# Attention in blocks of 512 queries: the third bank's sums of a block's first step are issued behind the next step's scores

## The chip, the cores and the metric

The kernel runs on the 8 cores of one Trainium2 chip. Each core works on one batch element of the input with the same program and the same weights; the cores exchange nothing. The time is the device time of the slowest core in microseconds (us). Of an execution that was profiled there is also the span of each core, from its first to its last instruction.

## What is computed

One encoder block, for x of 4096 positions by 1024 channels per core:

```
h = rmsnorm(x, g_mix);  z = h @ w_in            # q, k, v (4 heads) and u
s = q.k * scale - slope * |i - j|;  p = softmax(s)       # two softmaxes a head
a = p[0] - lam * p[1];  o_da = rmsnorm(a @ v, g_subln) * (1 - lambda_init)
o_ft = Re(2-D DFT of u) per group, then a 128 x 128 map
x = x + concat(o_da, o_ft) @ w_out
h = rmsnorm(x, g_ffn);  up = width-3 depthwise conv of (h @ w_up)
x = x + (silu(gate) * val) @ w_down;  y = rmsnorm(x, g_final)
```

Attention is bidirectional: each of the 4 heads takes all 4096 keys for each query, twice (the two components of the differential attention, 64 channels each). The values have 128 channels.

## The kernel before, in words

The program has three stages that follow each other. The first (up to line 524) projects the input and keeps keys, values and u on the core. The second (lines 527 to 832) is attention with the Fourier mixing beside it. The third (from line 837) is the output projection and the MLP. The change is in the second stage alone, in the list of instructions that TensorE (PE) works through, `b_tensor`.

**Blocks and steps.** Attention runs over 32 blocks n of one head h and one group r of 512 queries. A block has 32 steps kt, one for each tile of 128 keys; `steps` counts them through (si, 1024 in all). A step has three parts:

- scores, `qk` (lines 631 to 653): for each of the two components c one matmul of 512 columns (queries from QB, keys from KH) into one half of a pair of PSUM banks, `pa` for even steps and `pb` for odd ones. In the four steps in which the keys lie in the block's own query range (the diagonal, kt from 4r to 4r+3) a component takes two or three matmuls instead of one (lines 647, 649, 650).
- exp, on ScalarE (ACT, line 730): one activation over the 128 x 1024 scores of a step into the buffer `Eb[si % 4]`. It waits for the scores (s_qk) and for the sums that last used its buffer (s_av, four steps earlier).
- sums, `av` (lines 655 to 671): 8 matmuls, idx 0 to 7 (four groups of 128 queries for each component), each with 128 of the exp values as weights and 129 columns moving (the values and a column of ones, which gives the softmax's denominator). They are accumulated in PSUM over the block's 32 steps.

PE runs the scores two steps ahead: at step si it issues the scores of si + 2 (which wait until exp si has read its bank pair), then the sums of si. All of it is in the order in which the program writes it; nothing is reordered by a planner.

**The four banks of sums.** The sums of a block take three banks g = 0, 1, 2, which hold idx 0-2, 3-5 and 6-7. `bank(n, g)` is number (3n + g) % 4 of four banks, so the blocks go round: bank 0 of block n is the spare bank (g = 3) of block n - 1, bank 1 of block n was bank 0 of n - 1, and bank 2 of block n was bank 1 of n - 1. The spare bank is used in between by the small jobs of `uses` (a DFT step "z", its second half "y", the last part "t", or "turn", the transposing of the finished output of the block before).

**Who empties them.** When the last step's sums are done VectorE (DVE) copies the three banks to SBUF (`Oul`, line 822), in the order 0, 1, 2: the first copy waits for idx 2 of step 31, the second for idx 5 (s_avb), the third for the whole step (s_av), and each counts up s_oev. In the next block's step 0 the sums wait in front of idx 0 for the last job of the spare bank (line 665), in front of idx 3 for the first copy, and in front of idx 6 for the second copy (line 667).

Of the kernel before, what the change touches and what calls it, by code (L numbers as in the profile page):

```python
# [17 lines left out]
NT = S_LEN // 128  # L18
# [12 lines left out]
def build_program():  # L31
# [25 lines left out]
    with ExitStack() as st:  # L57
        def sb(name, shape, dt, stack=st):
            return stack.enter_context(nc.sbuf_tensor(name, shape, dt))

        def sem(name):
            return st.enter_context(nc.semaphore(name))
# [28 lines left out]
        with ExitStack() as phab:  # L91
# [7 lines left out]
            VA = VAf[:].rearrange("p (t h v) -> p t h v", h=NH, v=129)  # L99
# [427 lines left out]
            with ExitStack() as ph:  # L527
                NE = 4
                Eb = sb("Eb", [128, NE, 2, 512], BF16, ph)
# [16 lines left out]
                s_qk, s_exp, s_av, s_avb = sem("b_qk"), sem("b_exp"), sem("b_av"), sem("b_avb")  # L546
                s_oev, s_fin = sem("b_oev"), sem("b_fin")
# [7 lines left out]
                def bank(n, g):  # L555
                    b0 = (3 * n + g) % 4 * 512
                    return pq[:, b0:b0 + 512]


                def uses_of(n):  # L560
                    if n == 0:
                        u = [(13, "z", 0), (17, "y", 0), (22, "z", 1), (26, "y", 1)]
                    elif n < 22:
                        u = [(s0, "z", 3 * n - 1 + i) for i, s0 in enumerate((5, 13, 22)) if 3 * n - 1 + i < 64]
                        u += [(s0, "y", 3 * n - 1 + i) for i, s0 in enumerate((9, 16, 26)) if 3 * n - 1 + i < 64]
                    elif n < 30:
                        u = [(s0, "t", 4 * (n - 22) + i) for i, s0 in enumerate((5, 10, 15, 23))]
                    else:
                        u = []
                    if n >= 1:  # L570
                        u.append((19, "turn", n - 1))
                    return sorted(u)

                uses = [uses_of(n) for n in range(len(blocks))]

                def use_evicted(kind, i):
                    return {"z": s_zev, "y": s_yev, "t": s_fev, "turn": s_mix}[kind], i + 1
# [52 lines left out]
                def b_tensor(e):  # L630
                    def qk(si):
                        n, h, r, kt = steps[si]
                        a = kt - 4 * r
                        ps = pa if si % 2 == 0 else pb
                        if kt == 0:
                            e.wait_ge(s_qld[n % 2], 64 * (n // 2 + 1))
                            e.wait_ge(s_qb, 4 * (n + 1))
                        for c in range(2):
                            lhs = KH[h][:, c, kt * 128:(kt + 1) * 128]
                            first = None  # L640
                            if a < 0:
                                ins = first = e.matmul(ps[:, c * 512:(c + 1) * 512], lhsT=lhs, rhs=QB[n % 2][:, c, 0, :], start=True, stop=True)  # L642
                            elif a > 3:
                                ins = first = e.matmul(ps[:, c * 512:(c + 1) * 512], lhsT=lhs, rhs=QB[n % 2][:, c, 1, :], start=True, stop=True)  # L644
                            else:
                                m = (a + 1) * 128
                                first = e.matmul(ps[:, c * 512:c * 512 + m], lhsT=lhs, rhs=QB[n % 2][:, c, 1, 0:m], start=True, stop=False)
                                if a < 3:
                                    e.matmul(ps[:, c * 512 + m:(c + 1) * 512], lhsT=lhs, rhs=QB[n % 2][:, c, 0, m:512], start=False, stop=False)
                                ins = e.matmul(ps[:, c * 512 + m - 128:c * 512 + m], lhsT=ident[:], rhs=Cd[:, h, :], start=False, stop=True)  # L650
                            if c == 0 and si >= 2:
                                first._wait_ge(s_exp, si - 1)
                        ins.then_inc(s_qk, 1)

                    def av(si):
                        n, h, r, kt = steps[si]
                        if si + 2 >= len(steps):
                            e.wait_ge(s_exp, si + 1)
                        for c in range(2):
                            for j in range(4):  # L660
                                idx = c * 4 + j
                                g, k = divmod(idx, 3)
                                if kt == 0 and k == 0 and n >= 1:
                                    if g == 0:
                                        e.wait_ge(*use_evicted(*uses[n - 1][-1][1:]))
                                    else:
                                        e.wait_ge(s_oev, 3 * (n - 1) + g)
                                ins = e.matmul(bank(n, g)[:, k * 129:(k + 1) * 129], lhsT=Eb[:, si % NE, c, j * 128:(j + 1) * 128], rhs=VA[:, kt, h, :], start=(kt == 0 and k == 0), stop=(kt == NT - 1 and idx in (2, 5, 7)))  # L668
                                if kt == NT - 1 and idx in (2, 5):
                                    ins.then_inc(s_avb, 1)  # L670
                        ins.then_inc(s_av, 1)

                    def step_z(n, b):
                        ps = bank(n, 3)
                        for g in range(4):
                            for ri in range(2):
                                ins = e.matmul(ps[ri * 64:(ri + 1) * 64, g * 128:(g + 1) * 128], lhsT=mix[:, 4 + g, b * 64:(b + 1) * 64], rhs=G[:, g, ri * 128:(ri + 1) * 128], start=(g == 0), stop=(g == 3))  # L677
                        ins.then_inc(s_z, 1)

                    def step_y(n, b):  # L680
                        if b == 0:
                            e.wait_ge(s_mbl, 32)
                        e.matmul(bank(n, 3), lhsT=MB[:, b // 32, b % 32, :], rhs=Zb[b % 2][:], start=True, stop=True).then_inc(s_y, 1)  # L683

                    def step_t(n, m):
                        q, g = divmod(m, 4)
                        if g == 0:
                            e.wait_ge(s_y2[q % 2], 32 * (q // 2 + 1))
                        for k in range(YC):
                            ins = e.matmul(bank(n, 3)[:, k * 64:(k + 1) * 64], lhsT=Y2[:, q % 2, k, g * 128:(g + 1) * 128], rhs=T2[:], start=(k == 0), stop=(k == YC - 1))  # L690
                        ins.then_inc(s_f, 1)

                    def turn(m):
                        e.wait_ge(s_on, m + 1)
                        ptv = bank(m + 1, 3).bitcast(BF16)
                        for j in range(4):
                            ins = e.transpose(ptv[:, j * 128:(j + 1) * 128], on_t[:, j, :], ident[:])
                        ins.then_inc(s_tr, 1)
# [4 lines left out]
                    for si, (n, h, r, kt) in enumerate(steps):  # L703
                        if si + 2 < len(steps):
                            qk(si + 2)
                        av(si)
                        for i, (s0, kind, u) in enumerate(uses[n]):
                            if s0 == kt:
                                if i >= 1:
                                    e.wait_ge(*use_evicted(*uses[n][i - 1][1:]))  # L710
                                elif n >= 1:
                                    e.wait_ge(s_oev, 3 * n)
                                if kind == "z":
                                    step_z(n, u)
                                elif kind == "y":
                                    step_y(n, u)
                                elif kind == "t":
                                    step_t(n, u)
                                else:
                                    turn(u)  # L720
# [106 lines left out]
                with nc.Block(no_gpsimd_drain=True) as block:  # L827
                    block.sync(b_sync)
                    block.gpsimd(b_pool)
                    block.tensor(b_tensor)  # L830
                    block.scalar(b_scalar)
                    block.vector(b_vector)
# [5 lines left out]
        with ExitStack() as ph:  # L838
# [34 lines left out]
            for b in range(NB):  # L873
# [3 lines left out]
                for j in range(4):  # L877
                    k = 4 * b + 5 + j
# [309 lines left out]
```

## Time and profile before

| | |
|---|---|
| time, median of 3 runs | 2414.88 us (2376.42, 2414.88, 2457.72) |
| time of the profiled execution | 2369.24 us |
| span of its slowest core (core 5), on which all rows stand | 2367.7 us |
| spans of the 8 cores | 2353.5 to 2367.7 us |
| first exp to end of the last one | 290.6 to 1287.3 us, by the timeline |
| PE busy over the span | 2280.1 us (96%) |
| PE weight loads busy (PEld) | 1586.4 us (67%) |
| ScalarE (ACT) busy | 1521.6 us (64%) |
| VectorE (DVE) busy | 1300.2 us (55%) |
| the 1024 exps, busy together | 969.8 us |

Busy time of an engine is the union of its instructions' records. A matmul's record is longer than the time that it keeps others from starting (the ends are modelled and overlap), so for PE the distance between starts says what a piece of work takes, and a wait can lie inside a group that reads as busy; the weight loads (PEld) show such a wait as idle time. The same holds for ScalarE: an activation starts in the records before the one ahead of it has ended, so its rate is read from the distance between ends.

### The profile page before, as it was taken

How to read it: one execution, taken by the hardware profiler on the slowest of the kernel's cores; microseconds unless marked ns; L12 is line 12 of the kernel's file. 1: busy time of each engine (PE TensorE's matmuls, PEld its weight loads, DVE VectorE, ACT ScalarE, POOL GpSimd, SP SyncE). 2: the span in 40 equal slices, each digit the busy share in tenths (PEclk: the TensorE clock that was granted, in tenths of full speed). 3: DMA queues.
4: the chain of work that ended last, by engine and by line, in shares of the span. 5: the costliest groups of instructions: out<-in, count | busy, mean ns of one | idle time of the engine just before them, and what ended most of it. 6: DMA issues, size and time to landing. Idle time of an engine off the chain costs nothing. (4 is left out here: it accounts for less than half of the span.)

```text
span 2367.7 us, 50066 instructions; the slowest of 8 cores (2353.5 to 2367.7 us)
## 1 busy us (share of the span) xinstructions
PE 2280.1 (96%) x20312; PEld 1586.4 (67%) x20312; DVE 1300.2 (55%) x1949; ACT 1521.6 (64%) x1890; POOL 334.2 (14%) x334
## 2 busy tenths in 40 slices
PE   4899999999999999999998999999999999999998
PEld 2344477777777777777775675858586776858584
DVE  3775324444433334466552675848576675848484
ACT  3443299999999999999997543525253443525252
POOL 2000000000000000000000231313122221313131
PEclk8999999999999999999999999999999999999999
DMA  9455263333223211333320734425243534435251
GB/s 174 118 141 131 69 60 46 48 48 46 41 41 48 42 38 41 71 64 64 69 59 11 240 121 126 155 76 181 87 156 99 160 107 144 133 114 160 62 170 45
DMA packets 201827, 225.30 MB, mean 95 GB/s; under 512 B 135376, under 2 KB 160592, under 8 KB 200144
## 3 DMA queue, kind: packets, MB, share of 16 engines
q1 hardware_dynamic: 150544, 198.51, 29.1%
q0 software_dynamic: 51056, 23.60, 8.3%
q8 instruction: 163, 2.67, 0.5%
q14 instruction: 64, 0.52, 0.1%
HBM read 199.78 MB, written 48.76 MB: 105 GB/s over the span
## 5 line engine op out<-in xcount | busy, mean ns | idle before, releaser
L730 ACT ACTIVATE Eb<-p 128x1024 bf16<-128x1024 f32 x1024 | 969.8, 1036 | 26.9 <-PE p L644 9.9
L668 PEld LDWEIGHTS p<-VA,Eb 128*128 128x128 bf16 x8192 | 546.1, 98 | 229.7 <-issue 10.5
L668 PE MATMUL p<-VA,Eb 128*128 128x129 bf16 x8192 | 641.3, 221 | 5.7 <-issue 1.3
L1043 PE MATMUL p<-mixT,wup 128*128 128x257 bf16 x5632 | 628.2, 275 | 10.2 <-DMA wup<-wup_s 5.8
L1043 PEld LDWEIGHTS p<-mixT,wup 128*128 128x128 bf16 x5632 | 554.0, 98 | 84.7 <-issue 12.2
L1073 ACT ACTIVATE tgv<-p,wcv 128x512 f32<-128x512 f32 x352 | 273.6, 777 | 253.0 <-PE p L1043 253.0
L1126 DVE SCALAR_TENSOR_TENSOR tgv<-p,wcv,tgv 128x512 f32<-128x512 f32 x352 | 263.9, 750 | 92.9 <-ACT tgv L1073 92.9
L1016 PE MATMUL p<-Wdn,aT 128*128 128x512 bf16 x1408 | 308.5, 379 | 0.0
L987 POOL TENSOR_TENSOR aT<-tgv 128x512 bf16<-128x512 f32 x176 | 223.8, 1272 | 423.1 <-DVE tgv L1127 423.1
L1127 DVE SCALAR_TENSOR_TENSOR tgv<-p,wcv,tgv 128x512 f32<-128x512 f32 x352 | 264.3, 751 | 12.5
L1016 PEld LDWEIGHTS p<-Wdn,aT 128*128 128x128 bf16 x1408 | 137.8, 98 | 165.9
L288 PE MATMUL p<-hT,mixT 128*128 128x512 bf16 x768 | 175.9, 387 | 13.8 <-DVE Qst L511 11.9
L628 POOL TENSOR_TENSOR ssb<-ssb,mhalf 128x4 f32<-128x4 f32 x32 | 33.1, 1035 | 943.5 <-DVE ssb L764 943.5
L288 PEld LDWEIGHTS p<-hT,mixT 128*128 128x128 bf16 x768 | 75.8, 99 | 110.6 <-issue 25.0
L644 PE MATMUL p<-QB,KT 128*128 128x512 bf16 x448 | 133.9, 380 | 0.0
L642 PE MATMUL p<-QB,KT 128*128 128x512 bf16 x448 | 133.8, 380 | 0.0
L1067 ACT ACTIVATE junkF<-xA 128x1024 bf16<-128x1024 f32 x20 | 21.1, 1057 | 166.2 <-DVE xA L1110 166.2
L786 DVE CAST Zb<-p 128x512 bf16<-128x512 f32 x64 | 44.3, 692 | 149.4 <-PE p L677 149.3
L822 DVE COPY Oul<-p 128x387 f32<-128x387 f32 (+1 forms) x96 | 43.5, 509 | 139.4 <-PE p L668 139.4
L997 PE MATMUL p<-Wout,mixT 128*128 128x512 bf16 x512 | 118.1, 385 | 1.2 <-PEq L827 1.2
L1086 ACT ACTIVATE tgv<-tgv 128x512 f32<-128x512 f32 x176 | 109.2, 621 | 10.9 <-DVE tgv L1127 10.9
L791 DVE CAST Yb<-p 128x512 bf16<-128x512 f32 x64 | 44.1, 690 | 123.3 <-PE p L683 123.2
(173 smaller groups left out, 1839.2 us busy)
## 6 DMA issues: line engine op xcount, KB each, us to landing
wup<-wup_s SPq DMA_DIRECT2D x176, 512.0 KB, 3.7
xt<-x SPq DMA_DIRECT2D x32, 512.0 KB, 4.0
wup_s<-w_up POOLq DMA_DIRECT2D x16, 704.0 KB, 8.3
xA<-x SPq DMA_DIRECT2D x20, 512.0 KB, 4.5
y<-xA SPq DMA_DIRECT2D x20, 512.0 KB, 2.7
QB<-q_s SPq DMA_DIRECT2D x128, 64.0 KB, 3.0
y_s<-Yb SPq DMA_DIRECT2D x64, 128.0 KB, 1.7
xA<-y_s SPq DMA_DIRECT2D x16, 512.0 KB, 6.7
```

What stands on the lines that cost most here:

```text
L288: ins = e.matmul(pc[:, bank * 512:(bank + 1) * 512], lhsT=win_sb[:, kc // 2, kc % 2, col0:col0 + 128], rhs=hT[hs][:, kc, :], start=(kc == ...
L642: ins = first = e.matmul(ps[:, c * 512:(c + 1) * 512], lhsT=lhs, rhs=QB[n % 2][:, c, 0, :], start=True, stop=True)
L644: ins = first = e.matmul(ps[:, c * 512:(c + 1) * 512], lhsT=lhs, rhs=QB[n % 2][:, c, 1, :], start=True, stop=True)
L668: ins = e.matmul(bank(n, g)[:, k * 129:(k + 1) * 129], lhsT=Eb[:, si % NE, c, j * 128:(j + 1) * 128], rhs=VA[:, kt, h, :], start=(kt == 0 ...
L730: ins = e.activation(out=Eb[:, si % NE, :, :].rearrange("p c n -> p (c n)"), in_=ps[:, 0:1024], func=AF.Exp, scale=0.125)
L987: e.tensor_tensor(out=aT[:, i, :], in0=tgv[n % 2][:, 0, :], in1=tgv[n % 2][:, 1, :], op=ALU.mult).then_inc(s_aT, 1)
L997: ins = e.matmul(pp[:, half * 512:(half + 1) * 512], lhsT=mix[:, kc, k * 128:(k + 1) * 128], rhs=Wout[:, kc, half * 512:(half + 1) * 512], ...
L1016: ins = e.matmul(pp[:, half * 512:(half + 1) * 512], lhsT=aT[:, i, j * 128:(j + 1) * 128], rhs=Wdn[:, i, half * 512:(half + 1) * 512], sta ...
L1043: ins = e.matmul(pp[:, 255 + half * 257:512 + half * 257], lhsT=wup[n % NW][:, gv, kc, :], rhs=mixF[:, kc * MP + col:kc * MP + col + 257], ...
L1073: e.activation(out=tgv[n % 2][:, gv, :], in_=pair("up", 2 * n + gv)[:, 256:768], func=AF.Identity, scale=wcv[:, 1, ch:ch + 1], bias=wcv[:, ...
L1126: e.scalar_tensor_tensor(out=tgv[n % 2][:, gv, :], in0=pp[:, 255:767], scalar=wcv[:, 0, ch:ch + 1], in1=tgv[n % 2][:, gv, :], op0=ALU.mult ...
L1127: e.scalar_tensor_tensor(out=tgv[n % 2][:, gv, :], in0=pp[:, 257:769], scalar=wcv[:, 2, ch:ch + 1], in1=tgv[n % 2][:, gv, :], op0=ALU.mult ...
```

## The change

The sums of a step are issued by bank. In step 0 of each block but the first, the sums of banks 0 and 1 are issued alone (6 matmuls). The two matmuls of bank 2 for step 0 (idx 6 and 7), with their wait for the second copy, are issued in step 1, behind the scores that step 1 issues (those of step 3) and ahead of the sums of step 1. s_av, which frees the exp buffer, is counted by the last matmul of bank 2, so for step 0 it comes after the scores of step 3. The number of matmuls is the same, 8192 sums among them; the other engines' instructions, their order and their waits are unchanged.

```diff
-                    def av(si):
+                    def av(si, banks):
                         n, h, r, kt = steps[si]
                         if si + 2 >= len(steps):
                             e.wait_ge(s_exp, si + 1)
-                        for c in range(2):
-                            for j in range(4):
-                                idx = c * 4 + j
-                                g, k = divmod(idx, 3)
-                                if kt == 0 and k == 0 and n >= 1:
-                                    if g == 0:
-                                        e.wait_ge(*use_evicted(*uses[n - 1][-1][1:]))
-                                    else:
-                                        e.wait_ge(s_oev, 3 * (n - 1) + g)
-                                ins = e.matmul(bank(n, g)[:, k * 129:(k + 1) * 129], lhsT=Eb[:, si % NE, c, j * 128:(j + 1) * 128], rhs=VA[:, kt, h, :], start=(kt == 0 and k == 0), stop=(kt == NT - 1 and idx in (2, 5, 7)))
-                                if kt == NT - 1 and idx in (2, 5):
-                                    ins.then_inc(s_avb, 1)
-                        ins.then_inc(s_av, 1)
+                        for g in banks:
+                            if kt == 0 and n >= 1:
+                                if g > 0:
+                                    e.wait_ge(s_oev, 3 * (n - 1) + g)
+                                elif uses[n - 1]:
+                                    e.wait_ge(*use_evicted(*uses[n - 1][-1][1:]))
+                                else:
+                                    e.wait_ge(s_oev, 3 * (n - 1))
+                            for idx in range(3 * g, min(3 * g + 3, 8)):
+                                c, j = divmod(idx, 4)
+                                ins = e.matmul(bank(n, g)[:, idx % 3 * 129:(idx % 3 + 1) * 129], lhsT=Eb[:, si % NE, c, j * 128:(j + 1) * 128], rhs=VA[:, kt, h, :], start=(kt == 0 and idx % 3 == 0), stop=(kt == NT - 1 and idx in (2, 5, 7)))
+                            if kt == NT - 1 and g < 2:
+                                ins.then_inc(s_avb, 1)
+                            if g == 2:
+                                ins.then_inc(s_av, 1)
 ...
-                        av(si)
+                        if kt == 0 and n >= 1:
+                            av(si, (0, 1))
+                        elif kt == 1 and n >= 1:
+                            av(si - 1, (2,))
+                            av(si, (0, 1, 2))
+                        else:
+                            av(si, (0, 1, 2))
```

On PE, at the start of a block (the place is the start of block 6), the order before is this. L642 are scores, L668 the sums; b_exp is s_exp, b_oev is s_oev (the copies), d_yev is the spare bank's last job.

```order
L668 MATMUL p<-VA,Eb 128x129 x8
L642 MATMUL p<-QB,Wout 128x512 [waits b_exp]
L642 MATMUL p<-QB,Wout 128x512
L668 MATMUL p<-VA,Eb 128x129 [waits d_yev]
L668 MATMUL p<-VA,Eb 128x129 x2
L668 MATMUL p<-VA,Eb 128x129 [waits b_oev]
L668 MATMUL p<-VA,Eb 128x129 x2
L668 MATMUL p<-VA,Eb 128x129 [waits b_oev]
L668 MATMUL p<-VA,Eb 128x129
L642 MATMUL p<-QB,Wout 128x512 [waits b_exp]
L642 MATMUL p<-QB,Wout 128x512
L668 MATMUL p<-VA,Eb 128x129 x8
```

The second wait for a copy stands ahead of the last two sums of step 0, and so ahead of the scores of step 3. Of the changed kernel the same place reads as follows, with the sums at L669.

```order
L669 MATMUL p<-VA,Eb 128x129 x8
L642 MATMUL p<-QB,Wout 128x512 [waits b_exp]
L642 MATMUL p<-QB,Wout 128x512
L669 MATMUL p<-VA,Eb 128x129 [waits d_yev]
L669 MATMUL p<-VA,Eb 128x129 x2
L669 MATMUL p<-VA,Eb 128x129 [waits b_oev]
L669 MATMUL p<-VA,Eb 128x129 x2
L642 MATMUL p<-QB,Wout 128x512 [waits b_exp]
L642 MATMUL p<-QB,Wout 128x512
L669 MATMUL p<-VA,Eb 128x129 [waits b_oev]
L669 MATMUL p<-VA,Eb 128x129 x9
```

The second wait for a copy has moved behind the two scores, and the two sums of step 0 stand with the eight of step 1 in one row of ten.

## Rows read from the trace of the kernel before

**Rows 1.** The cores: span from first to last instruction and mean granted TensorE clock.

```profile
core 3: 2355.0 us, clock 0.992
core 4: 2353.5 us, clock 0.992
core 5: 2367.7 us, clock 0.987
```

**Rows 2.** Windows: busy us (instructions) of each engine, clock, DMA share; attention and two parts.

```profile
core 5: us, PE busy (x) PEld busy (x) DVE busy (x) ACT busy (x) POOL busy (x), PEclk, DMA share, GB/s
288.00:1289.00 1001.00, 992.25 (x11644) 733.18 (x11644) 433.97 (x694) 971.08 (x1026) 60.62 (x60) 1.00 0.30 50
...
400.00:600.00 200.00, 199.19 (x2326) 145.90 (x2324) 81.17 (x142) 193.03 (x204) 14.33 (x12) 1.00 0.32 45
...
1000.00:1200.00 200.00, 199.05 (x2426) 150.59 (x2425) 114.99 (x135) 197.83 (x211) 9.16 (x11) 1.00 0.31 63
```

**Rows 3.** Timeline of PE, start of block 6: start us, us, line, what, count.

```profile
480.57 0.61 PE L642 MATMUL p<-QB,Wout 128*128 128x512 bf16 x2
481.02 0.62 PE L668 MATMUL p<-VA,Eb 128*128 128x129 bf16 x8
481.49 0.61 PE L642 MATMUL p<-QB,Wout 128*128 128x512 bf16 x2
481.93 0.97 PE L668 MATMUL p<-VA,Eb 128*128 128x129 bf16 x8
482.74 0.59 PE L642 MATMUL p<-QB,Wout 128*128 128x512 bf16 x2
483.17 0.62 PE L668 MATMUL p<-VA,Eb 128*128 128x129 bf16 x8
483.63 0.59 PE L642 MATMUL p<-QB,Wout 128*128 128x512 bf16 x2
```

**Rows 4.** Timeline of ACT, same place: exps of steps 0 to 4 of block 6.

```profile
480.39 1.05 ACT L730 ACTIVATE Eb<-p 128x1024 bf16<-128x1024 f32 x1
...
481.29 1.06 ACT L730 ACTIVATE Eb<-p 128x1024 bf16<-128x1024 f32 x1
...
482.20 1.07 ACT L730 ACTIVATE Eb<-p 128x1024 bf16<-128x1024 f32 x1
...
483.37 1.02 ACT L730 ACTIVATE Eb<-p 128x1024 bf16<-128x1024 f32 x1
...
484.29 1.02 ACT L730 ACTIVATE Eb<-p 128x1024 bf16<-128x1024 f32 x1
```

**Rows 5.** Timeline of the weight loads (PEld), same place; [idle before].

```profile
482.60 0.13 PEld L668 LDWEIGHTS p<-VA,Eb 128*128 128x128 bf16 x2 [0.28 <-issue]
```

**Rows 6.** Timeline of DVE, same place: the three copies of block 5's banks.

```profile
481.46 0.56 DVE L822 COPY Oul<-p 128x387 f32<-128x387 f32 x1 [3.40 <-PE p L668]
...
481.94 0.55 DVE L822 COPY Oul<-p 128x387 f32<-128x387 f32 x1
...
482.40 0.41 DVE L822 COPY Oul<-p 128x258 f32<-128x258 f32 x1
```

**Rows 7.** Timeline of PE around job "z" (L677) in step 5 of block 6.

```profile
486.73 0.62 PE L668 MATMUL p<-VA,Eb 128*128 128x129 bf16 x8
487.27 0.41 PE L677 MATMUL p<-G,mixT 128*64 128x128 bf16 x8
487.62 0.61 PE L642 MATMUL p<-QB,Wout 128*128 128x512 bf16 x2
488.06 0.62 PE L668 MATMUL p<-VA,Eb 128*128 128x129 bf16 x8
```

**Rows 8.** Start of block 16 (diagonal steps): ACT's exps of steps 1 to 3.

```profile
796.28 1.02 ACT L730 ACTIVATE Eb<-p 128x1024 bf16<-128x1024 f32 x1
...
797.29 1.02 ACT L730 ACTIVATE Eb<-p 128x1024 bf16<-128x1024 f32 x1
...
798.55 1.02 ACT L730 ACTIVATE Eb<-p 128x1024 bf16<-128x1024 f32 x1 [0.24 <-PE p L650]
```

**Rows 9.** Start of block 16: the weight load behind the wait.

```profile
797.67 0.13 PEld L668 LDWEIGHTS p<-VA,Eb 128*128 128x128 bf16 x2 [0.25 <-issue]
```

**Rows 10.** Windows after attention, columns as in rows 2.

```profile
1287.00:1310.00 23.00, 12.69 (x55) 5.47 (x54) 9.72 (x19) 2.70 (x4) 1.55 (x2) 0.70 0.46 134
1310.00:1330.00 20.00, 14.85 (x96) 8.65 (x95) 10.40 (x13) 9.42 (x13) 2.17 (x4) 0.86 0.95 318
```

## The prediction

> **What bounds the kernel now.** I read the views from coarse to fine. The cores lie within 14.2 us of each other, and the trace is that of the slowest [rows 1]. The windows next: over the attention stage ScalarE is busy 971.08 of 1001 us, PE 992.25, at a granted clock of 1.00 [rows 2]. Two engines are full, so a wait is worth something only if it reaches the one that ends last. A block of 32 steps takes 31.4 us in the earlier part (204 exps in 200 us, 0.980 us each) and 30.3 us in the later part (211 exps) [rows 2].
>
> Then the start of a block on PE. The usual distance from one step's scores to the next is 0.88 to 0.89 us (482.74 to 483.63) where PE waits for nothing, and 0.92 (480.57 to 481.49) where it does [rows 3]. What it waits for in the second case is exp: the exp of step 0 ends at 480.39 + 1.05 = 481.44 [rows 4], and the scores that overwrite its banks start at 481.49, 0.05 later. At the block's start the distance is 1.25 (481.49 to 482.74), and the group of eight sums reads 0.97 where it reads 0.62 elsewhere [rows 3]: 0.35 us of waiting inside the sums of step 0. The weight loads show 0.28 us of it as idle, ahead of the last two [rows 5]. These two wait for the second copy: it ends at 481.94 + 0.55 = 482.49 [rows 6] and the weights behind the wait load at 482.60. The first copy ends at 482.02, and is the cause of the rest of the 0.35, some 0.06.
>
> Last, what exp makes of it. By the distance between ends, exps that wait for nothing follow each other at 0.92 (481.29 + 1.06 = 482.35, then 482.20 + 1.07 = 483.27) [rows 4]. PE needs 0.885 for a plain step and is the faster of the two by 0.03; it falls behind where it has something extra to do, and catches up 0.03 a step. The exp of step 3 ends at 483.37 + 1.02 = 484.39 (the rows' last digit leaves 0.01 open), 1.13 after the one before, and the next again 0.91 to 0.92 later. So of PE's 0.35 us ScalarE loses 0.21, and it does not get that back, since it runs at its own rate before and after. The missing 0.14 is slack: PE may be late by some 0.11 before exp notices, which the loop gives as well: scores start 0.05 after an exp ends and last 0.61 [rows 3], the exp that reads them starts 0.04 later (482.74 + 0.59 = 483.33, 483.37) and lasts 1.02, together 1.72 for two steps, against 2 x 0.917 = 1.83 that two exps need. **Attention is therefore a loop of PE and exp in which every extra piece of PE costs its length less about 0.11, provided that PE had caught up before it**; job z is such a piece (486.73 to 488.06 is 1.33, so 0.45 extra) [rows 7].
>
> **The change, part by part.** It removes the position of one wait: in step 0 PE now needs only the first copy. The six sums of banks 0 and 1 start at 481.93 [rows 3], wait 0.06 for the first copy as now, and have given up PE by about 481.93 + 6 x 0.057 + 0.06 = 482.33 (0.057 is 0.885 less two scores of 0.215 each, by eight). The scores of step 3 wait for the exp of step 1, which ends at 482.35, so they start at 482.40 instead of 482.74. That is where the gain arises, 0.34 us.
>
> It adds nothing, but moves two sums, 2 x 0.057 = 0.11 us, and one wait. The wait is reached at 482.40 + 0.44 = 482.84 (0.44 from scores to sums, 481.49 to 481.93 [rows 3]). The copy ended at 482.49, and its wait was let go by 482.60 + 0.03. So it is met 0.2 us early: **no wait in the new place**. Behind it stand ten sums, 0.57 us, and then the scores of step 4, free to start at 483.41. The exp that they wait for ends at 483.27, 0.05 more is 483.32: they are 0.09 late, inside the 0.11 of slack. The exp of step 3 can then follow at its own rate, and that of step 4 too: scores done at 483.41 + 0.60, exp from 484.05 to 485.07, and the rate of exp itself would have ended it at 483.27 + 2 x 0.917 = 485.10. I take the loss from the moved pair as 0, with 0.11 as its upper bound. By the next job, four steps on, PE has made up 4 x 0.03 and meets z in the same state as now [rows 7]; z, y, t and turn keep their cost.
>
> Also moved is s_av of step 0, which the exp of step 4 waits for. It comes with the second of the ten sums, at about 482.95 and a matmul's length of 0.22 later; that exp starts at 484.0 at the earliest. No cost: 0.8 us of cover. SP and POOL are passed by nothing; DVE's copies start with step 31's sums, which do not change, and the chain of DVE after them has until step 19 (turn).
>
> The sum: there are 31 block starts. At 24 of them exp is the rate before and after, and each gives 0.21 us. At seven of them a diagonal step stands beside the start (blocks 15, 16 and 31 begin with the diagonal; blocks 8, 9, 24 and 25 follow one that ends with it), PE is the slower there and a wait costs in full: at block 16 exps end 1.01 apart and then 1.26 (797.29 and 798.55 with 1.02 each) [rows 8], 0.25, and the weight load waits 0.25 [rows 9]. The sum is 24 x 0.21 + 7 x 0.25 = 5.0 + 1.8 = **6.8 us less**. Bounds: with the moved pair charged in full, 31 x 0.11 less, 3.4 us; with PE's whole 0.35 at every start, 10.9 us. I take the middle since both ends of it were read from exp itself. Nothing after attention moves except earlier by as much: the chain there is PE.
>
> On the rate of exp a rule can be weighed. Rows 4 give 0.917. The Trainium skill, "ScalarE: Activation LUTs", section "What ACT_TABLE_LOAD costs", has an activation with immediate scale and bias at 186 ns + 0.833 ns an element and neighbours overlapping by about 93 ns: 0.946 us for 1024, as an estimate. By that a start would lose 1.13 - 0.946 = 0.18, and the sum would be 24 x 0.18 + 1.8 = 6.1 us. The measured rate decides; the two differ by 0.7 us.
>
> **From its own execution to the median.** The profiled execution took 2369.24 us; with 6.8 less it would be 2362.4. The median of the runs shown is 2414.88, 45.6 above it, and the three lie 81 us apart, twelve times the effect. On the scale of the median I forecast 2414.9 - 6.8 = **2408 us**; the change is -0.3% on either. About 2% is what a measurement of this kernel can tell from no change.
>
> **Rivals.**
>
> A. *The wait is hidden anyway.* ScalarE is busy 97% of the stage and PE's weight loads 73% (733.18 of 1001) [rows 2]; if exp has enough scores in hand, PE's pause costs nothing. For it: the pause shows as no idle time of ScalarE. Against it: the end of exp moves by 0.21 in rows 4. Time: 2369 for the execution, 2415 for the median. The Trainium skill, "Perfetto Trace Analysis", section "Identifying the Most-Contended Engine", would choose it: it takes the engine with the highest occupancy, and for TensorE the share of LDWEIGHTS. By that rule it is 97% against 73%. 10%.
>
> B. *The pair costs what it weighs.* If PE has not caught up at the block's end (a job y in step 26 leaves it five steps x 0.03), the slack is used up, and the moved 0.11 us appears at exp's end in step 4: 31 x (0.21 - 0.11), with the diagonal ones in full 24 x 0.10 + 1.8 = 4.2 us less. Against it: in rows 3 and 4 PE waits for exp right before the start. 2365 and 2411. 10%.
>
> C. *Slower: the clock at the stage's end.* After attention the granted clock is 0.70 of full over 23 us and 0.86 over 20 us, while PE is busy 12.69 and 14.85 us [rows 10]; its levels are 1.2 and 2.4 GHz. How much of the start of the third stage falls into the lower one differs from core to core: the mean clocks 0.992 and 0.987 go with spans of 2353.5 and 2367.7 [rows 1], 14.2 us. The change makes PE arrive 7 us earlier and shifts every later pause against the moments at which the clock changes. If the slowest core draws one such difference more, the result is 2369.2 - 6.8 + 14.2 = 2376.6, or 2422 on the median: slower than before. It decides from 13.6 us more at 1.2 GHz, where work of 6.8 us takes twice its time. For it: the spread exists without any change. Against it: eight cores already draw, and the slowest has drawn badly. 10%, and within it 3% for more than 2% slower, as a whole run may be (2457.72 against 2376.42 with the same kernel).
>
> D. *It doesn't do what it says*, because the second copy comes later than PE in the new place: it would have to be 0.2 us late, and the three copies follow each other back to back [rows 6]. Then the wait only changes place and the result is A's. 2%.
>
> **How the numbers follow.** The forecast has 68%; A, B, C and D 10, 10, 10 and 2. The range must hold both scales: from the profiled execution less the most the change can give, 2369 - 11 = 2358, up to a median whose middle run is a long one. I take 2357 to 2442, the upper end between the highest run less 6.8 (2451) and the median with C (2422). Faster by over 2% would be 48 us, four times the upper bound; only the scatter of runs could show it: 3%. Slower by over 2%: 4% with C's tail. Within 2%: 93%.
>
> **What will show it.** In the profile of the changed kernel: (1) the first group of sums of a block has six matmuls, the scores of step 3 start 0.9 us after those of step 2 instead of 1.25; (2) a group of ten sums reads as 0.57 + 0.17 = 0.74 with no gap in the weight loads; (3) the ends of exps 2 and 3 of a block are 0.92 apart instead of 1.13; (4) a block in the earlier part takes 31.2 instead of 31.4 us, and the stage ends 6 to 7 us sooner counted from its first exp; (5) z costs what it costs now. The forecast is wrong if the group of ten shows a wait, if exp 4 ends late, or if the gain of the stage is under 4 us; and wrong for the whole if the stages after it take longer by as much as attention gives.

## The result, and the profile after

The changed kernel takes 2369.76 us in the median of ten runs (2363.23 to 2480.89); of the kernel before, ten runs have now a median of 2377.14 us (2371.56 to 2457.72). The ratio is **0.9962, 95% interval 0.9948 to 0.9975**: faster by 0.4%, resolved, and far under 2%. The profiled execution took 2363.23 us. In some runs of either kernel the cores of one die (four of the eight) have a lower granted clock (0.93 to 0.98) and run up to 5% longer; the ratio leaves them out, and two of the three runs that the prediction had (2414.88 and 2457.72) are of that kind.

The slowest core is now core 3:

```profile
span 2361.7 us, 50066 instructions; the slowest of 8 cores (2351.7 to 2361.7 us)
PE 2274.5 (96%) x20312; PEld 1585.4 (67%) x20312; DVE 1299.5 (55%) x1949; ACT 1518.4 (64%) x1890; POOL 334.4 (14%) x334
```

PE is busy 5.6 us less with the same number of instructions: the wait inside the sums read as busy. The timeline of PE at the start of block 6 (start us, us, line, what, count) answers to [rows 3]; the sums are L669 now.

```profile
482.86 0.61 PE L642 MATMUL p<-QB,Wout 128*128 128x512 bf16 x2
483.30 0.62 PE L669 MATMUL p<-VA,Eb 128*128 128x129 bf16 x8
483.77 0.61 PE L642 MATMUL p<-QB,Wout 128*128 128x512 bf16 x2
484.22 0.56 PE L669 MATMUL p<-VA,Eb 128*128 128x129 bf16 x6
484.69 0.60 PE L642 MATMUL p<-QB,Wout 128*128 128x512 bf16 x2
485.13 0.73 PE L669 MATMUL p<-VA,Eb 128*128 128x129 bf16 x10
485.70 0.59 PE L642 MATMUL p<-QB,Wout 128*128 128x512 bf16 x2
486.13 0.62 PE L669 MATMUL p<-VA,Eb 128*128 128x129 bf16 x8
486.59 0.59 PE L642 MATMUL p<-QB,Wout 128*128 128x512 bf16 x2
```

Six sums, then the scores of step 3, 0.92 after those of step 2 (1.25 before), then ten sums in one piece. The next distance is 1.01 (ten sums), the one after that 0.89. The weight loads of the ten (PEld, same place; idle time over 0.15 us would stand in brackets) show none, where [rows 5] had 0.28:

```profile
484.92 0.77 PEld L669 LDWEIGHTS p<-VA,Eb 128*128 128x128 bf16 x10
```

ScalarE's exps of steps 0 to 5 of block 6 answer to [rows 4]:

```profile
482.67 1.05 ACT L738 ACTIVATE Eb<-p 128x1024 bf16<-128x1024 f32 x1
...
483.58 1.06 ACT L738 ACTIVATE Eb<-p 128x1024 bf16<-128x1024 f32 x1
...
484.48 1.07 ACT L738 ACTIVATE Eb<-p 128x1024 bf16<-128x1024 f32 x1
...
485.38 1.09 ACT L738 ACTIVATE Eb<-p 128x1024 bf16<-128x1024 f32 x1
...
486.33 1.05 ACT L738 ACTIVATE Eb<-p 128x1024 bf16<-128x1024 f32 x1
...
487.25 1.05 ACT L738 ACTIVATE Eb<-p 128x1024 bf16<-128x1024 f32 x1
```

The ends are at 483.72, 484.64, 485.55, 486.47, 487.38 and 488.30: 0.91 to 0.92 apart all through. The exp of step 3 ended 1.13 after its neighbour before. Here exp no longer notices that a block starts. At block 16, where the diagonal stands at the start, the exps of steps 2 and 3 answer to [rows 8]:

```profile
797.30 1.02 ACT L738 ACTIVATE Eb<-p 128x1024 bf16<-128x1024 f32 x1
...
798.22 1.02 ACT L738 ACTIVATE Eb<-p 128x1024 bf16<-128x1024 f32 x1
```

They are 0.92 apart instead of 1.26. The exp of step 4 ends 0.96 after that of step 3, where undisturbed exps end 0.92 apart: here the moved pair does cost some 0.05.

```profile
799.18 1.02 ACT L738 ACTIVATE Eb<-p 128x1024 bf16<-128x1024 f32 x1
```

Job z costs what it cost: from the sums before it to those after it 488.80 to 490.14, 1.34 us, where [rows 7] have 1.33:

```profile
488.80 0.62 PE L669 MATMUL p<-VA,Eb 128*128 128x129 bf16 x8
489.35 0.41 PE L679 MATMUL p<-G,mixT 128*64 128x128 bf16 x8
489.69 0.61 PE L642 MATMUL p<-QB,Wout 128*128 128x512 bf16 x2
490.14 0.62 PE L669 MATMUL p<-VA,Eb 128*128 128x129 bf16 x8
```

**Attention measured by itself.** What the experiments below tell apart is some 0.1 us a block, and the whole time scatters by several us. In the traces the length of a block (from the end of the exp of step 2 to that of the next block's step 2, worked out from the exps of the eight cores) repeats, from block 2 on, within 0.01 us from core to core (rarely 0.02), and the changed kernel's second profile gives the same lengths as its first. The comparisons below are of these lengths: "attention" is the time from the end of exp 2 of block 2 to the end of the last exp, median of the cores; it holds 30 of the 31 block starts. Before it is 929.66 us, after it 922.90, **6.76 us less**; the 24 starts without a diagonal beside them give 0.21 to 0.22 each, the others 0.26 to 0.29. With the one start outside, 7.0. The time from the last exp to the end is 1076.77 before and 1076.78 after, median of the cores.

Block 0 is left out because it does not repeat. From the end of its exp 2 to that of block 1 it takes between 30.3 and 39.0 us on the 24 cores of the three profiles (one of before, two of after). It is longest where the granted clock of TensorE is below full in it: with a mean of 0.98 to 1.00 over the block it takes 30.3 to 33.9 us, with 0.90 to 0.95 it takes 34.4 to 39.0. Core 5 before is of the first kind (32.2 us), core 3 after of the second (38.8, at 0.90), and the difference is as large as the whole gain. From the first exp to the end of the last one the slowest core takes 996.67 before and 996.28 after, only 0.4 less. The 6.0 us by which the slowest core's span is shorter are 3.2 ahead of the first exp, 0.4 in attention and 2.4 behind it: **that it comes near 6.8 is luck of the two cores**, and the effect itself is seen only from block to block.

### The profile page after: what moved, and what is told of

Its sections match the earlier page's. It is cut to its first block and busy times, and to the rows that moved or that the text cites. A ratio compares the mean times of both kernels' runs of the same rounds, so it can differ in the third digit from the quotient of the medians.

```text
span 2361.7 us, 50066 instructions; the slowest of 8 cores (2351.7 to 2361.7 us)
## 1 busy us (share of the span) xinstructions
PE 2274.5 (96%) x20312; PEld 1585.4 (67%) x20312; DVE 1299.5 (55%) x1949; ACT 1518.4 (64%) x1890; POOL 334.4 (14%) x334
## 5 line engine op out<-in xcount | busy, mean ns | idle before, releaser
L669 PEld LDWEIGHTS p<-VA,Eb 128*128 128x128 bf16 x8192 | 546.6, 98 | 226.0 <-issue 7.4
L669 PE MATMUL p<-VA,Eb 128*128 128x129 bf16 x8192 | 637.4, 221 | 5.7 <-issue 5.4
L642 PE MATMUL p<-QB,KT 128*128 128x512 bf16 x448 | 133.9, 381 | 0.0
L1094 ACT ACTIVATE tgv<-tgv 128x512 f32<-128x512 f32 x176 | 109.1, 620 | 10.9 <-DVE tgv L1135 10.9
```

The costliest lines, as they stand in the source:

```text
L669: ins = e.matmul(bank(n, g)[:, idx % 3 * 129:(idx % 3 + 1) * 129], lhsT=Eb[:, si % NE, c, j * 128:(j + 1) * 128], rhs=VA[:, kt, h, :], sta ...
```

## The experiments

Theory L is the prediction's: a loop of PE and exp in which an extra piece of PE costs its length less about 0.11 us, where PE has caught up before it and catches up behind it. Its rivals: exp alone is the bound (A, as in the prediction), PE alone is (P), the order counts and not the wait (O), waits count and not the work moved (W), something outside attention gained too (M). Each length below stands on one profiled execution of eight cores.

### The same kernel again

> The changed kernel, timed again against the one before. Theory L (the loop of PE and exp: a wait costs its length less about 0.11 us of slack, and the change takes 0.21 us off exp at 24 starts and 0.26 at seven): 6.9 us less in the attention stage and nothing elsewhere, ratio 0.9971. Rival M (there is more than the loop: something after attention also gains, which would explain the 9 us that the first ratio of 0.9962 means): ratio 0.9962 again, and the time from the last exp to the end shorter by 2 us when cores of equal clock are compared.

Measured: 2369.68 us in the median, before 2377.34, ratio 0.9976, interval 0.9958 to 0.9994. Attention is the same to 0.002 us, and the time behind the last exp is 1077.34 us, 0.6 more than in either of the first two profiles. The 2 us that M wants there do not show. But this time, of the same instructions, has medians from 1075.5 to 1079.0 us in the ten profiles of all the runs here, so a single profile could not show 2 us surely; that nothing outside attention gained is likely, and not shown to better than that. The forecast 0.9971 lies inside both intervals. That the first ratio means 9 us is within its own width of 3 us to either side.

### The wait put back, the two sums left where they are

```diff
                         if kt == 0 and n >= 1:
                             av(si, (0, 1))
+                            e.wait_ge(s_oev, 3 * (n - 1) + 2)
                         elif kt == 1 and n >= 1:
```

> The changed kernel, but PE waits for the second copy at the end of step 0, ahead of the scores of step 3, as before; the two sums stay in step 1. Theory L: the whole gain goes, each block from 2 on is 0.21 us longer than in the changed kernel (0.26 to 0.27 beside a diagonal), 6.9 us in all, ratio to before 1.000; PE's distance between the scores of steps 2 and 3 is 1.25 us again. Rival O (it is the order of the matmuls, not the wait, that gains): blocks as long as in the changed kernel, ratio 0.997.

Measured: ratio 0.9992 (0.9978 to 1.0006); attention 929.48 us, 6.57 more than the changed kernel, 0.195 to 0.215 us for a plain block and 0.26 to 0.27 beside a diagonal. PE at the start of block 6, and the weight load behind the wait:

```profile
490.36 0.60 PE L642 MATMUL p<-QB,Wout 128*128 128x512 bf16 x2
490.81 0.56 PE L669 MATMUL p<-VA,Eb 128*128 128x129 bf16 x6
491.50 0.59 PE L642 MATMUL p<-QB,Wout 128*128 128x512 bf16 x2
491.93 0.73 PE L669 MATMUL p<-VA,Eb 128*128 128x129 bf16 x10
...
491.47 0.13 PEld L642 LDWEIGHTS p<-QB,Wout 128*128 128x128 bf16 x2 [0.28 <-ACT Eb L739]
```

The 0.28 us of idle time are back, ahead of the scores of step 3 (the profile names exp as the releaser; the copy is the wait that was added). O falls: the order without the wait's new place gives 0.2 us of the 6.8. One number of the expectation was wrong. I wrote that the distance of the scores would be 1.25 again; it is 1.14, since the two sums, 0.11, are no longer in between, and come in the next step.

### The copy of bank 1 made last, so that the wait is met too early

```diff
-                                    e.wait_ge(s_oev, 3 * (n - 1) + g)
+                                    e.wait_ge(s_oev, 3 * (n - 1) + (1, 3)[g - 1])
 ...
-                        for g in range(3):
+                        for g in (0, 2, 1):
```

> The changed kernel, but VectorE copies the banks in the order 0, 2, 1, so that the copy of bank 1, on which the two moved sums wait, ends 0.41 us later. Theory L: that copy is now met 0.28 us too late in the new place; blocks are 0.19 us longer than in the changed kernel (0.25 at two), 5.8 us in all, ratio to before 0.9995. The two sums of step 0 and the eight of step 1 show a gap in the weight loads of about 0.2 us. Rival A (in the new place a wait is hidden by the scores that are already issued): no change against the changed kernel, ratio 0.997.

Measured: ratio 0.9986 (0.9971 to 1.0001), attention 3.30 us longer than in the changed kernel, 0.10 to 0.12 a plain block. The sign is L's; the size is 3.3 of the 5.8 us expected. DVE (first row), PE and the weight loads at the start of block 6:

```profile
489.41 1.36 DVE L830 COPY Oul<-p 128x387 f32<-128x387 f32 x3 [3.40 <-PE p L669]
...
490.36 0.61 PE L642 MATMUL p<-QB,Wout 128*128 128x512 bf16 x2
490.92 0.73 PE L669 MATMUL p<-VA,Eb 128*128 128x129 bf16 x10
...
490.89 0.58 PEld L669 LDWEIGHTS p<-VA,Eb 128*128 128x128 bf16 x10 [0.42 <-issue]
```

The wait is there: the weight loads of the ten stand idle for 0.42 us ahead of the first (about 0.2 was expected; in the changed kernel they start 0.12 after the loads of the scores, 484.92 against 484.69 + 0.11, and in this one 0.30 later than that). The three copies take 1.36 us together in this order too, and the last ends at 490.77; in [rows 6] the second ended 0.55 + 0.48 = 1.03 after the first one's start. So the swap delays it by 0.33, not by the 0.41 that I took from the small copy's duration: copies overlap by 0.08. The sums start at 490.92 instead of 490.36 + 0.44 = 490.80: 0.12 late, where the expectation has 0.28. Half of the difference is the overlap; the rest is a margin that I had put too low there, 0.13 for the 0.2 of the prediction, and that did not enter the forecast for the blocks. By theory L, PE is then late by 0.12 and the 0.09 of the moved pair, and the slack takes 0.11 of it: 0.10, as measured; this working was made after the run. A falls for the new place: a wait there is not hidden by the scores ahead of it. The margin of the change is what is left: by the rows bank 1's copy may end about 0.2 us later than it does; that 0.33 is too much is measured.

### Both late banks moved to step 1

```diff
-                            av(si, (0, 1))
+                            av(si, (0,))
                         elif kt == 1 and n >= 1:
-                            av(si - 1, (2,))
+                            av(si - 1, (1, 2))
```

> The changed kernel, but bank 1's three sums of step 0 are moved as well: step 0 has three sums, step 1 has thirteen, no wait for a copy is left. Theory L: PE is 0.29 us late in step 1 instead of 0.11, the slack covers 0.11; blocks are 0.17 us longer than in the changed kernel, 5.0 us in all, ratio to before 0.9992: moving more work costs more than the last 0.06 us of waiting gives. Rival W (waits are what counts, moved work is free): as the changed kernel or 0.06 us a block shorter, ratio 0.9963 to 0.997.

Measured: ratio 0.9996 (0.9985 to 1.0008), attention 4.79 us longer than in the changed kernel, 0.16 to 0.17 a block (0.11 in blocks 15 and 16). PE at the start of block 6, and the exps of steps 3 and 4:

```profile
487.36 0.60 PE L642 MATMUL p<-QB,Wout 128*128 128x512 bf16 x2
487.81 0.90 PE L669 MATMUL p<-VA,Eb 128*128 128x129 bf16 x13
488.54 0.59 PE L642 MATMUL p<-QB,Wout 128*128 128x512 bf16 x2
...
488.06 1.08 ACT L738 ACTIVATE Eb<-p 128x1024 bf16<-128x1024 f32 x1
489.17 1.02 ACT L738 ACTIVATE Eb<-p 128x1024 bf16<-128x1024 f32 x1
```

Nothing waits for a copy here, and 4.79 of the 6.76 us are gone, as L had it (5.0): thirteen sums make the distance of the scores 1.18, and exp 4 ends 1.05 to 1.06 after exp 3. W falls. What is moved is free only as far as the slack goes.

### The slack measured: sums issued twice in a quiet step

```diff
                         else:
+                            if kt == 30 and n < NBK - 1:
+                                for idx in range(8):
+                                    c, j = divmod(idx, 4)
+                                    e.matmul(bank(n, idx // 3)[...], lhsT=Eb[...], rhs=VA[:, kt, h, :], start=False, stop=False)
                             av(si, (0, 1, 2))
```

The same with 2 and with 4 in place of 8. These three kernels count some of the sums of step 30 twice, so their output is wrong in that part; they serve for the time of a block alone.

> The changed kernel with two sums issued twice in step 30 of every block but the last (so the output differs there): 0.11 us more of PE work in a place where PE has caught up. Theory L (extra work costs its length less 0.11 us of slack, as long as steps follow in which PE can catch up): blocks 0.00 to 0.03 us longer where no diagonal stands near, 0.06 to 0.14 beside one, 1 us in all in attention. Rival P (in attention PE alone is the bound): every block 0.11 us longer, 3.5 us in all. Rival A (exp alone is the bound): 0.

> The same with four sums issued twice, 0.23 us of PE work. Theory L: blocks 0.11 to 0.14 us longer, 0.20 to 0.25 beside a diagonal, 4.3 us in all. Rival P: every block 0.23 us longer, 7.0 us in all. Rival A: 0.

> The same with all eight sums issued twice, 0.45 us of PE work, as much as job z. Theory L: blocks 0.34 to 0.36 us longer, 0.42 to 0.48 beside a diagonal, 10.9 us in all. Rival P: every block 0.45 us longer, 14.0 us in all. Rival A: 0.

| sums twice | PE work, us | a plain block (2 to 6) longer by | attention longer by | L | P |
|---|---|---|---|---|---|
| 2 | 0.11 | 0.000 | 0.87 | 1 | 3.5 |
| 4 | 0.23 | 0.113 | 4.16 | 4.3 | 7.0 |
| 8 | 0.45 | 0.339 | 10.75 | 10.9 | 14.0 |

The step is there: nothing for 0.11 us, then the whole of what is beyond it. 0.227 - 0.113 = 0.114 and 0.454 - 0.339 = 0.115 give the same slack twice (0.227 and 0.454 us are what four and eight doubled sums move the next ones by). Both one-engine rivals fall: P by the first row, A by the second and third. Blocks 14 and 30, which are followed by a start with the diagonal in it, are longer by 0.12 to 0.14, 0.26 and 0.49, and block 15 by 0.11, 0.23 and 0.46: there, where PE has no time to catch up, the work costs its full length or 0.03 more. At the other diagonals (blocks 7, 8, 23 and 24) it costs less, 0.05 to 0.09 with two sums and 0.40 to 0.43 with eight. Of the exps that follow the eight (ACT, block 6, steps 0 and 1),

```profile
486.18 1.04 ACT L742 ACTIVATE Eb<-p 128x1024 bf16<-128x1024 f32 x1
...
487.45 1.02 ACT L742 ACTIVATE Eb<-p 128x1024 bf16<-128x1024 f32 x1 [0.22 <-PE p L642]
```

the second ends 1.25 after the first. The profile shows 0.22 of it as idle time. After the four the second ends 1.00 to 1.02 after the first, a loss of 0.08 to 0.10, and no idle time is shown: the exps, which overlap by 0.1 elsewhere, merely stop overlapping:

```profile
483.99 1.05 ACT L742 ACTIVATE Eb<-p 128x1024 bf16<-128x1024 f32 x1
...
485.02 1.02 ACT L742 ACTIVATE Eb<-p 128x1024 bf16<-128x1024 f32 x1
```

### The jobs of the Fourier mixing spread over the block

```diff
-... enumerate((5, 13, 22)) ...
+... enumerate((5, 14, 24)) ...
-... enumerate((9, 16, 26)) ...
+... enumerate((9, 16, 29)) ...
```

> The changed kernel with the jobs z and y of blocks 1 to 21 spread evenly: z in steps 5, 14, 24 instead of 5, 13, 22, y in 9, 16, 29 instead of 9, 16, 26, so that PE catches up in the steps in which it now waits for exp. Theory L: 0.09 us a block less in those of blocks 1 to 21 that have their diagonal in the middle, 0 to 0.03 in others, 1.4 us in all in attention, ratio to before 0.9965. Rival P (PE is never ahead, so places don't matter): 0, ratio 0.9971. Rival Q: y in step 29 holds VectorE up so that the copies of the block's end come later, and the blocks get longer, by up to 0.2 us each, ratio 0.999.

Measured: 2367.60 us in the median, ratio 0.9970 (0.9955 to 0.9985); attention 921.89 us, 1.01 less than the changed kernel: 0.055 to 0.08 less in the blocks where 0.09 was expected, next to nothing in the others; 1.4 us in all was expected. The shortest attention of all runs, 0.1% less of it in the trace, but the time cannot tell it from the changed kernel: 0.9970 lies between that one's two ratios. Rival Q does not show, and P falls once more. A reason for the gain under L's sum, argued and not tested, is that PE now arrives late at the block's start: with y in step 29 the end of exp 0 of block 6 comes 0.99 after that of exp 31, where the changed kernel has 0.92.

## Why the prediction was right or wrong, point by point

- **The bound.** A loop of PE and exp with 0.11 us of slack: shown, 0.115 by the doses, and neither engine alone explains them.
- **The wait removed.** 0.21 us of exp at 24 starts and 0.25 at seven, 6.8 us in all: measured 0.21 to 0.22 and 0.26 to 0.29, 7.0 us in all. The wait put back alone takes back 6.57 of 6.76.
- **No wait in the new place**, 0.2 us of margin: shown by the weight loads, and bounded by the late copy.
- **The moved pair costs nothing**, 0.09 us late inside 0.11: shown for the plain starts. The exps of steps 3, 4 and 5 end 0.91 to 0.92 apart, and rival B (4.2 us) is out. At block 16 the prediction's 0.25 (1.26 less the 1.01 of a diagonal step) came near for another reason: exps 2 and 3 close up to 0.92, which gives 0.34, and the pair takes 0.05 back at exp 4; by the length of the block 0.28 is left.
- **A block takes 31.2 instead of 31.4 us**: 31.42 became 31.21 (block 6). The other half of that sign, a stage shorter by 6 to 7 us from its first exp, cannot be read as it stands: 0.4 on the slowest cores, 4.1 between the medians of the cores and 7.8 with the second profile of after, since block 0 varies by up to 9 us.
- **Rate of exp.** 0.917: all ends of undisturbed exps in every trace are 0.91 to 0.92 apart. The sum by the rows, 6.8, is nearer to the measured 7.0 than 6.1. With the estimate of 0.946 that the prediction worked out from the Trainium skill, "ScalarE: Activation LUTs", section "What ACT_TABLE_LOAD costs", the traces do not agree.
- **Rival A**, the wait is hidden anyway: ScalarE is busy 97% of attention, PE's weight loads 73%, and still a pause of PE alone was worth 7 us. By the rule of the Trainium skill, "Perfetto Trace Analysis", section "Identifying the Most-Contended Engine", ScalarE comes first; here that does not say what a pause of the other engine is worth.
- **Rival D**, a wait that only changes place, would need a copy later than it is; the late copy shows what that costs, and the changed kernel shows no such gap.
- **Rival C**, the clock after attention: the time after the last exp is 1076.8, 1076.8 and 1077.3 in three profiles (medians; 1074.6 to 1080.7 from core to core). Nothing of 14 us appeared. The clock did take several us of single cores, but in block 0, which lies ahead of the first changed place: the prediction looked for this draw behind attention alone.
- **"From its own execution to the median" failed.** This step put the forecast at 2414.9 - 6.8 = 2408; measured is 2369.76, 38 us lower. It took the median of three runs as the scale, and so charged 45.6 us from the profiled execution (2369.24) to the median without naming what they are. Over ten runs that term is 7.9 us (2377.14), and for the changed kernel 6.5. The prediction had the warning in its own numbers: the profiled execution and the lowest run (2376.42) lay 46 and 38 us below that median, 7 us from each other, and the three runs lay 81 us apart. On the scale of ten runs the same sum is 2377.14 - 6.8 = 2370.3, for 2369.76 measured, and on the profiled execution 2362.4, for 2363.23. That both come so close is partly luck: the ratio leaves 3 us to either side, and the cores on which the two spans stand differ by 6.6 us in block 0 alone.
- **What can be told from no change**, in the same step: "about 2%". The interval of the ratio came out at 0.13% to either side, so a change of 0.3% is not "no change". The chances for faster and for within 2% were set by that bound, and they hide the one thing that the rows did say, the sign.

## What to carry to other kernels

Where two engines feed each other through a double buffer, neither "the busier one" nor "either" is the bound: work out the slack of the loop (two periods of the slower engine less the round trip: the wait for the end of one exp, the scores, and the exp that reads them) and ask of each wait and each extra piece whether it exceeds the slack and whether the faster engine has caught up before it. A wait that stands in front of work which others need can be moved behind that work for nothing if what moves with it is shorter than the slack; move more, as with bank 1, and the gain goes. For changes of this size measure the repeated part in the trace, block by block, where it repeats to 0.01 us; look first at which part does not repeat (here block 0), and do not take the scale of time from the median of three runs that lie 81 us apart.

## What the runs showed of the hardware

- Activations of 128x1024 that follow each other without a wait end 0.917 us apart, while most of them start 0.90 apart; their records grow meanwhile from 1.02 to 1.09 us. The rate is in the ends, and a loss of up to 0.1 us shows as no idle time.
- The three copies from PSUM (0.56, 0.55, 0.41 us) take 1.36 together in either order: each starts some 0.08 us before the one ahead of it has ended.
- PE's plain step, two scores and eight sums of the same shapes, takes 0.885 us in the heads 0 and 2 and 0.889 to 0.891 in heads 1 and 3. I don't know why; no run was made on it.
- In blocks 9 to 13 two doubled sums cost 0.03 us where they cost 0.000 in blocks 2 to 6. PE's slower step in that head catches up by less, which may be the cause; but in blocks 26 to 29, where the step is as slow and the jobs beside it are others, they cost 0.001 to 0.004. The cause is open.
